# A weight ring of single slots up to block 202 with slots that join earlier, and separate banks for scores and outputs

## The edit

In the order of units, both units of gv now come ahead of mga1, and the GLA products that feed them run one step earlier. The ring stays one of single slots until block 202 (136 before); slots join it at six points, and two lone ones join behind the last scores for one block each. Buffers are moved to make the memory (og_T and q_T, attn, x_res). The scores of an item are in one of two banks, its compressed scores in a bank of their own half, and its outputs in another; two semaphores (`scores_read`, `on_stored`) stand for the shared one.

```diff
--- before.py
+++ after.py
@@ -72,7 +72,8 @@
 
 SB = 2048
 Q = 32
-SLOTS, EARLY, LATE = 11, 2, 2
+SLOTS, HOMES = 11, 22
+SLOT_UPPER_W, SLOT_EARLY, SLOT_LATE, SLOT_LOWER, SLOT_SMALL, SLOT_LONE = 11, 12, 14, 16, 18, 20
 SCRATCH = 2048
 
 
@@ -86,8 +87,9 @@
 def unit_table():
 
     table = dict(gq=(J, COL, KT))
-    for name in ("gr", "nq", "mga", "gv", "mgb", "pgla", "pnsa", "wout"):
-        table |= {f"{name}{u}": (J, COL, KT) for u in range(U)}
+    for name in ("gr0", "gr1", "nq0", "nq1", "mga0", "gv0", "gv1", "mga1", "mgb0", "mgb1", "pgla0", "pgla1", "pnsa0",
+                 "pnsa1", "wout0", "wout1"):
+        table[name] = (J, COL, KT)
     for n in range(FFN):
         width = min(COL, (D_FF - n * J * COL) // J)
         table |= {f"fg{n}": (J, width, KT), f"fu{n}": (J, width, KT)}
@@ -100,9 +102,8 @@
 OWN = [(name, b) for name in UNITS for b in range(UNIT_BLOCKS[name])]
 
 
-KV = {name: n for n, name in enumerate(["gk0", "gk1", "kc", "vc", "ks", "kw", "vs", "vw",
-                                        *(f"nsa{i}" for i in range(ITEMS))])}
 KV_STREAM = ["gk0", "gk1", "kc", "vc", "ks", "kw", "vs", "vw"]
+KV = {name: n for n, name in enumerate(KV_STREAM)}
 KV_BLOCKS = COL * KT // SB
 STEPS = len(KV_STREAM) * KV_BLOCKS
 
@@ -163,30 +164,32 @@
 
 
 LAST_KV = PLACE["kv", STEPS - 1]
-SINGLES = LAST_KV + SLOTS + EARLY + LATE
+SINGLES = LAST_KV + 80
 SINGLES -= (len(ORDER) - SINGLES) % 2
 PAIRS = (len(ORDER) - SINGLES) // 2
 TAIL_PAIRS, PIECE = 3, (2, 2, 2, 2, 1, 1, 1, 1)
 PIECE_FROM = [sum(PIECE[:i]) for i in range(len(PIECE))]
-
-
-DOUBLE_OF = {**{slot: slot // 2 for slot in range(SLOTS)}, **{SLOTS + i: 6 + i // 2 for i in range(EARLY + LATE)}}
-LOWER_DOUBLE, SMALL_DOUBLE, DOUBLE_SLOTS = 8, 9, 10
+DOUBLE_SLOTS = 10
+LAST_SCORES = OWN_STEPS + 2 * NSA_LEAD + NSA_EACH * (ITEMS - 2) + 1
+
+
+JOINS = {LAST_BLOCK["gv1"]: (SLOT_EARLY, SLOT_EARLY + 1), LAST_BLOCK["gv1"] + 4: (SLOT_SMALL,),
+         LAST_BLOCK["hidden"]: (SLOT_LATE, SLOT_LATE + 1), PLACE["kv", STEPS - 3]: (SLOT_LOWER,),
+         LAST_KV: (SLOT_UPPER_W, SLOT_LOWER + 1, SLOT_SMALL + 1),
+         PLACE["own", LAST_SCORES]: (SLOT_LONE, SLOT_LONE + 1)}
 
 
 def place_blocks():
 
 
 
-    free, held = deque((s, 0) for s in range(SLOTS)), [0] * (SLOTS + EARLY + LATE)
+    free, held = deque((s, 0) for s in range(SLOTS)), [0] * HOMES
     places, done = [], 0
     for n in range(SINGLES):
         while not free:
-            free.append((places[done][0], done + 1))
-            if done == LAST_BLOCK["gv1"]:
-                free.extend((SLOTS + i, done + 1) for i in range(EARLY))
-            if done == LAST_BLOCK["hidden"]:
-                free.extend((SLOTS + EARLY + i, done + 1) for i in range(LATE))
+            if places[done][0] < SLOT_LONE:
+                free.append((places[done][0], done + 1))
+            free.extend((s, done + 1) for s in JOINS.get(done, ()))
             done += 1
         slot, after = free.popleft()
         places.append((slot, held[slot], after))
@@ -200,10 +203,10 @@
 def place_pairs():
 
 
-    freed = {LOWER_DOUBLE: LAST_KV + 1, SMALL_DOUBLE: LAST_KV + 1, DOUBLE_OF[SLOTS - 1]: LAST_KV + 1}
+    freed = {}
     for n, (slot, _, _) in enumerate(PLACES):
-        d = DOUBLE_OF[slot]
-        freed[d] = max(freed.get(d, 0), n + 1)
+        if slot < SLOT_LONE:
+            freed[slot // 2] = n + 1
     order, held, places = sorted(freed, key=lambda d: (freed[d], -d)), {d: 0 for d in freed}, []
     for m in range(PAIRS):
         d = order[m % DOUBLE_SLOTS]
@@ -214,8 +217,6 @@
 
 
 PAIR_PLACES = place_pairs()
-SMALL_FIRST = next(m for m, (d, _, _) in enumerate(PAIR_PLACES) if d == SMALL_DOUBLE)
-
 
 def after_unit(name):
 
@@ -269,19 +270,20 @@
         root_junk = sb("root_junk", P, 1)
         chunk_off = sb("chunk_off", P, GF, NCH)
         R_GATE_B, R_GATE_A = region(4 * K), region(4 * K)
-        og_T = sb("og_T", P, KT, T)
-        q_T = sb("q_T", P, KV_HEADS, GROUP, T)
+        R_OG = region(8 * K)
+        og_T, q_T = at("og_T", (P, KT, T), R_OG), at("q_T", (P, KV_HEADS, GROUP, T), R_OG + 4 * K)
 
         R_SMALL, R_GLA_R = base[0], region(4 * K)
         gla_r, gate_a, gate_b = (at(n, (P, U, COL), r) for n, r in
                                  (("gla_r", R_GLA_R), ("gate_a", R_GATE_A), ("gate_b", R_GATE_B)))
         r_gate = at("r_gate", (P, COL), R_GATE_A)
         staged = at("staged", (P, U, COL), R_GATE_B)
+        attn = sb("attn", P, NT, GLA_HEADS * T)
         gla_mask = sb("gla_mask", P, CONSTS["gla_mask"])
+        assert base[0] - R_SMALL == 8 * K
         w2_sb = sb("w2_sb", P, 2, 2, HD)
         rs_b = sb("rs_b", P, SEQ)
         q_dec = sb("q_dec", P, GF, T)
-        attn = sb("attn", P, NT, GLA_HEADS * T)
         hid = sb("hid", P, CMP_HIDDEN)
         R_HID = region(K)
         hid_gate, diag = at("hid_gate", (P, CMP_HIDDEN), R_HID), at("diag", (P, NT, P), R_HID)
@@ -297,10 +299,11 @@
         R_X, R_GK, R_B, R_LOG, R_KSW = (region(s * K) for s in (16, 8, 8, 8, 8))
         assert base[0] <= nc.sbuf_usable_end, (base[0], nc.sbuf_usable_end)
 
-        double = [at(f"double{i}", (P, 2 * SB), r) for i, r in enumerate(
-            [R_RING + 16 * K * d for d in range(6)] + [R_GK, R_X, R_LOWER, R_SMALL])]
-        R_SLOTS = [R_RING + 8 * K * i for i in range(SLOTS)] + [r + 8 * K * i for r in (R_GK, R_X) for i in range(2)]
-        ring += [at(f"ring{s}", (P, SB), R_SLOTS[s]) for s in range(SLOTS, SLOTS + EARLY + LATE)]
+        R_SLOTS = [r + 8 * K * i for r in (*(R_RING + 16 * K * d for d in range(6)), R_GK, R_X, R_LOWER, R_SMALL)
+                   for i in range(2)] + [R_OG, R_KSW]
+        assert R_W == R_SLOTS[SLOT_UPPER_W]
+        double = [at(f"double{d}", (P, 2 * SB), R_SLOTS[2 * d]) for d in range(DOUBLE_SLOTS)]
+        ring += [at(f"ring{s}", (P, SB), R_SLOTS[s]) for s in range(SLOTS, HOMES)]
 
         ring_lo = [at(f"ring_lo{s}", (P, SB), r, F32R) for s, r in enumerate(R_SLOTS)]
         h_tok = at("h_tok", (P, NT, D), R_X)
@@ -337,9 +340,9 @@
 
         act_T = at("act_T", (P, KT_FF, T), R_GATE_A)
         merged = at("merged", (P, U, COL), R_OWN)
-        x_res = at("x_res", (P, U, COL), R_KSW + 4 * K)
+        x_res = at("x_res", (P, U, COL), R_LOG + 4 * K)
         m_T = at("m_T", (P, KT, T), R_LOG)
-        x1 = at("x1", (P, U, COL), R_LOG + 4 * K)
+        x1 = x_res
         f_T = at("f_T", (P, KT, T), R_KSW)
         y = at("y", (P, U, COL), R_KSW + 4 * K)
         g_fin = at("g_fin", (P, U, COL), R_UPPER)
@@ -355,13 +358,13 @@
         names = """first_landed0 first_landed1 xT_tile0 xT_tile1 first_w_hi first_w_lo first_h_hi first_h_lo const_landed own_T_landed xT_landed0 xT_landed1 xT_landed2 xT_landed3 own_ready h_lo_ready xres_landed y_gained y_scaled xT_zeroed pool_zeroed dve_zeroed act_zeroed par_landed x_landed0 x_landed1 ws_landed gate_landed
             masks_landed gla_mask_landed gains_landed w2_landed out_stored
             hid_zeroed attn_zeroed keep_ones keep_ready block_done acc_stored0 acc_stored1
-            kv_done kv_stored0 kv_stored1 tp_ready tp_stored0 tp_stored1 dve_step act_step
+            kv_done scores_read on_stored kv_stored0 kv_stored1 tp_ready tp_stored0 tp_stored1 dve_step act_step
             hi_ready lo_ready kv_half_done h_hi_ready lr_hi_ready lr_lo_ready squares_ready folded ws_ready ms_ready root_ready rs_ready
             ms_in_ready ones_ready diag_ready attn_ready
             nega_ready ln_ready b_ready factor_ready own_exp k_dec_ready r_gate_ready
             flat_ready hid_gate_ready sumsq_gla nmax_ready p_exp p_ready pv_done
             merged_ready sumsq_ffn sigmoid_ready sumsq_out y_ready""".split()
-        S = {n: ctx.enter_context(nc.semaphore(n)) for n in names + [f"landed{s}" for s in range(SLOTS + EARLY + LATE)] + [
+        S = {n: ctx.enter_context(nc.semaphore(n)) for n in names + [f"landed{s}" for s in range(HOMES)] + [
             f"pair_landed{d}" for d in range(DOUBLE_SLOTS)] + [f"piece_landed{i}" for i in range(len(PIECE))] + [f"half_landed{i}" for i in range(1, 2 * HALVED)]}
         block = ctx.enter_context(nc.Block())
 
@@ -375,6 +378,14 @@
         def tp_stored(name):
 
             return S[f"tp_stored{TP[name] % 2}"], TP[name] // 2 + 1
+
+        def scores_of(i):
+
+            return kv_bank[i % 2][0][:, :], kv_bank[0][1][:, 0:NCMP]
+
+        def output_bank():
+
+            return kv_bank[1][1][:, 0:P]
 
         def kv_stored(name):
 
@@ -456,7 +467,7 @@
                 sp.dma_start(h_tok[:, t, :], x_all[t]).then_inc(S[f"x_landed{t}"], 16)
             sp.dma_start(w2_sb[:, :, :, :], w2).then_inc(S["w2_landed"], 16)
 
-            sp.wait_ge(S["kv_done"], ITEMS)
+            sp.wait_ge(S["pv_done"], ITEMS)
             sp.dma_start(x_res[:, :, :], x_own).then_inc(S["xres_landed"], 16)
             sp.wait_ge(S["y_ready"], 1)
             sp.dma_start(out[:, (U - 1) * COL:], y[:, U - 1, :]).then_inc(S["out_stored"], 16)
@@ -472,6 +483,10 @@
```

(41 more changed lines are left out.)

## The computation

```python
def block(x):                                   # SEQ 256, D 2048, one layer, fp32
    h = rms_norm(x, g_mix)
    z = h @ w_in                                # gq, gk, gv, gr, glr, nq, nkv, ngate, mgate
    log_a = log_sigmoid(glr @ w_gla_gate + b) / 16
    # GLA: 4 heads, chunks of 64, decayed state carried from chunk to chunk
    attn = where(causal, (gq*exp(b)) @ (gk*exp(-b)).T, 0)
    o_gla = rms_norm(attn @ gv + q_dec @ state) * silu(gr)
    # NSA: 16 query heads, 4 kv heads; three branches, gated per head
    k_cmp, v_cmp = compress(k_c), compress(v_c)             # 15 compressed positions
    o_nsa = g0 * softmax(q k_cmp) v_cmp + g1 * softmax(q k_s) v_s + g2 * softmax(q k_w) v_w
    merged = sigmoid(mga) * (o_gla @ w_proj_gla) + sigmoid(mgb) * (o_nsa @ w_proj_nsa)
    x = x + merged @ w_out
    h = rms_norm(x, g_ffn)
    x = x + (silu(h @ w_gate) * (h @ w_up)) @ w_down        # D_FF 5632
    return rms_norm(x, g_final)
```

## The kernel as it stood

| | |
|---|---|
| median of 3 runs | 833.2 us (833.16 to 833.98) |
| the profiled execution | 830.97 us, span 829.1 us |
| spans of the working cores | 827.8 to 829.1 us |
| spans of the idle partners | 761.2 to 771.1 us |
| TensorE busy | 759.1 us (92%) |
| GpSimd busy | 254.7 us (31%) |
| DMA | 331.29 MB, mean 400 GB/s |
| chain that ended last | TensorE 64%, DMA 31% |

### Profiler output for the unedited kernel

The page is one execution under the profiler, slowest core; times in us unless marked ns, Lnnn a source line. Parts: engine busy times, 40 slices in busy tenths (PEclk is TensorE's granted clock), DMA queues, the critical chain, the costliest instruction groups (busy, mean ns, idle before and its releaser), DMA issues.

```text
span 829.1 us, 9599 instructions; the slowest of 8 cores (761.2 to 829.1 us)
## 1 busy us (share of the span) xinstructions
PE 759.1 (92%) x4156; PEld 391.0 (47%) x4156; DVE 202.2 (24%) x312; ACT 145.1 (18%) x215; POOL 254.7 (31%) x245
## 2 busy tenths in 40 slices
PE   8999999999999999999999999999777787877776
PEld 6956665757767765556344433333222222422221
DVE  7734654222253132331333120100000000000000
ACT  7422542111111122321232100100000000000000
POOL 8753444332233333442311122222112112211300
PEclk9999999999999999999999999999999999999999
DMA  8999999988879999999999999999999999999995
GB/s 308 395 419 397 428 401 389 398 318 335 336 259 379 386 380 365 396 426 426 423 432 429 430 431 430 431 430 431 430 431 430 431 430 431 430 430 433 430 426 242
DMA packets 35908, 331.29 MB, mean 400 GB/s; under 512 B 4117, under 2 KB 4629, under 8 KB 7322
## 3 DMA queue, kind: packets, MB, share of 16 engines
q0 software_dynamic: 33120, 323.50, 94.2%
q1 hardware_dynamic: 2170, 5.86, 1.9%
q10 hardware_dynamic: 576, 1.31, 0.5%
HBM read 330.13 MB, written 0.52 MB: 399 GB/s over the span
## 4 chain that ended last, share of the span: by engine, by line
PE 64%; DMA 31%; DVE 2%; issue 2%; ACT 1%; POOL 0%; POOLq 0%; ACTq 0%
PE bank L645 34%; DMA double<-wpairs,par 25%; PE bank L692 15%; PE bank L681 5%; DMA double<-wtail,par 5%; PE bank L797 2%; PE bank L708 2%; PE bank L835 1%; PE bank L860 1%; DMA x_T<-x_rows,par 1%; PE bank L585 1%; PE bank L845 1%; PE bank L783 0%; PE bank L857 0%; PE bank L755 0%
## 5 line engine op out<-in xcount | busy, mean ns | idle before, releaser
L486 POOL DMA_INDIRECT ring<-wstream,par x134 | 143.9, 1074 | 219.4 <-PE bank L692 119.3
L645 PE MATMUL bank<-double,f_T 128*64 128x512 f32 (+1 forms) x768 | 159.5, 561 | 32.6 <-DMA double<-wpairs,par 32.6
L546 POOL DMA_INDIRECT double<-wpairs,par x83 | 82.1, 989 | 295.2 <-PE bank L645 230.8
L645 PE MATMUL bank<-ring,h_own_T 128*64 128x512 f32 x576 | 128.7, 596 | 1.8 <-DVE h_own_T L1392 1.8
L645 PEld LDWEIGHTS bank<-double,f_T 128*64 128x64 f32 x768 | 53.9, 136 | 133.5 <-issue 89.8
L1418 DVE TENSOR_TENSOR ring_lo<-ring,w_hi 128x1024 fp32r<-128x1024 f32 x63 | 76.9, 1225 | 148.8 <-ACT w_hi L1080 145.6
L1080 ACT ACTIVATE w_hi<-ring 128x1024 fp32r<-128x1024 f32 x62 | 65.3, 1057 | 232.1 <-PE bank L692 166.9
L692 PE MATMUL bank<-h_hi,w_hi 128*128 128x256 f32 x376 | 102.0, 289 | 2.0 <-DVE h_lo L1337 2.0
L692 PE MATMUL bank<-h_hi,ring_lo 128*128 128x256 f32 x376 | 99.6, 283 | 1.5 <-issue 0.9
L645 PE MATMUL bank<-double,act_T 128*64 128x512 f32 x352 | 80.8, 599 | 20.9 <-DMA double<-wpairs,par 19.8
L692 PE MATMUL bank<-h_lo,w_hi 128*128 128x256 f32 x376 | 99.5, 283 | 0.4 <-issue 0.4
(11 more groups left out here) (202 smaller groups left out, 561.4 us busy)
## 6 DMA issues: line engine op xcount, KB each, us to landing
ring<-wstream,par POOLq DMA_INDIRECT x134, 15.6
h_tok<-x_all SPq DMA_DIRECT2D x2, 1024.0 KB, 16.1
double<-wpairs,par POOLq DMA_INDIRECT x83, 39.1
ring<-wfirst ACTq DMA_DIRECT2D x2, 256.0 KB, 4.3
ring<-wfirst ACTq DMA_DIRECT2D x1, 512.0 KB
h_own_T<-own_rows SPq DMA_DIRECT2D x1, 512.0 KB, 10.0
ws<-wsmall SPq DMA_DIRECT2D x1, 512.0 KB, 15.7
w_gate_sb<-w_gate SPq DMA_DIRECT2D x1, 512.0 KB, 18.9
```

The source lines that it names most:

```text
L486: nc.gpsimd.indirect_dma_start(ring[PLACES[n][0]][:, :], None, stream_rows, every_row, element_offset=(n - HALVED) * P * SB, bounds_check= ...
L546: nc.gpsimd.indirect_dma_start(double[d][:, :], None, pair_rows, bass.IndirectOffsetOnAxis(ap=row_index[:, 0:1], axis=0), element_offset=m ...
L645: end = nc.tensor.matmul(acc_of(name)[j * T:(j + 1) * T, 0:width], stationary(name, k, j), w[:, i * width:(i + 1) * width], start=k == 0 a ...
```

## A guess before measuring

The ring bounds the kernel before 360 us, then the bytes left for saturated DMA engines. Gain 7.0 - 0.8 - 1.3 = 4.9 us, giving 828.3 us, range 825.5 to 832.0.

## Timing with the edit

New time over old: 0.9972, so close to no change.

| | before | after |
|---|---|---|
| median, 22 runs each | 832.47 us | 830.11 us |
| ratio, 95% interval | | 0.9972 [0.9959, 0.9984] |
| profiled execution, span | 829.1 us | 826.0 us |
| spans of the working cores in it | 827.8 to 829.1 us | 824.9 to 826.0 us |

The kernel became faster by 0.28% (2.4 us, by the interval 1.3 to 3.4 us). The forecast was 4.9 us.

A forecast was written before the change was run, and what follows sets the result against it.

The forecast's parts named there:

- the main mechanism: From 296 to 360 us: gv1's two slots join near 296 us, not 341, filling a transfer shortfall of 7.0 us.
- the ramp: At the start of the stretch to be filled, 1.3 us of the gain stays lost, an estimate.
- Slots that join later: Ring slots joining after gv1's, the two lone ones too, meet a saturated queue and add nothing.
- The waits that the new banks remove: They lie where TensorE idles 3.2 us in 160, off the path.
- The cost of single blocks: Some 66 more blocks move as singles, at 429 GB/s instead of 431: 0.5% of 160 us, 0.8 us back.
- The way to the slower side that was named: At block 202 the first pair waits, the queue runs dry by 4.87 us; 837 us in all, slower 0.09.
- The other danger named: gv's products wait for u_T, one part of the slower outcome of 837 us; slower 0.09.

The follow-up runs named there:

- the second set of runs: The full change, unaltered, timed again against the kernel before on the same chip as other experiments: 830.65 us, ratio 0.9967 [0.9948, 0.9986].

## Afterwards

### Why the forecast had the main mechanism right, two steps wrong and the size at twice

The change made the kernel 0.28% faster (832.47 to 830.11 us, ratio 0.9972 [0.9959, 0.9984]), where 4.9 us or 0.6% were forecast. The direction was right, and the gain was sized at twice what it is. The time itself came closer than the gain, partly by luck: the kernel before measured 832.47 us beside the change and not the 833.2 us that the forecast started from.

**The main cause of the gain** is that the DMA engines become saturated 45 us earlier and stay so. The forecast said that unit gv1 ends four steps sooner, that its two ring slots join near 296 us instead of 341, and that the idle DMA time from there to 360 us is filled. The trace shows just this: three gathers 0.27 us apart at 296 us, and 420 GB/s instead of 383 from 296 to 360 us, 5.5 us of transfers brought forward (7.0 less 1.3 for the ramp was forecast, 5.7). Both figures are core 1's, which had the largest shortfall; the other three working cores bring 4.2 to 5.2 us forward. The ramp of 1.3 us was an estimate, and on core 1 the rows leave about 1.5 us of the 7.0 unfilled. The old order of units put back into the changed kernel takes all of the gain away and more: 374 GB/s from 296 to 341 us, ratio 1.0017 [1.0008, 1.0026].

**Slots that join later were said to add nothing. That step was wrong**, and the full change hid it, since it has both parts. That the sum took no harm from it is luck: the kernel that was timed had the slots. With the new order of units alone, on the ring of before with its 15 slots and its pairs from block 136, the same lead was won (419 GB/s instead of 374) and then lost: the ring was full, GpSimd waited 8.82 us for the first pair's memory, and from 390 to 400 us only 247 GB/s moved instead of 419. Its ratio is 1.0001 [0.9985, 1.0017]. The forecast saw that the queue was saturated in the kernel before and took that as a property of the stretch. It came from the number of blocks ahead: as long as TensorE is the slower side, being further ahead needs room to be ahead in. The long single ring is that room. With pairs from block 146 the changed kernel falls to 362 GB/s at 440 to 460 us and loses 1.4 us on the working cores. The later slots and the length of the single ring were not tried apart from each other, so how the 2.8 us between the new order alone and the full change (829.1 and 826.3 us on the working cores) divide among them is open.

**The waits that the new banks remove were put off the path. Wrong too.** With the old banks put back, TensorE idles 3.7 us from 400 to 480 us instead of 0.95, the rate there is 418 GB/s instead of 426, and the working cores' gain shrinks from 3.2 to 2.0 us (measured on two chips, each against the kernel before). TensorE was not on the path of before in that stretch, but the lead makes it so: full slots come free at its pace.

**The cost of single blocks was sized at 0.8 us and is 1.1 us**: 427 GB/s instead of 430 over 160 us. With 50 more single blocks, to block 252, 560 to 680 us moves 427 GB/s instead of 431, and the working cores take 1.2 us longer. With pairs from block 146 the rate from 480 to 560 us is back at 431 GB/s. So it is the size of the gathers, as forecast, and only the term was too small. The Trainium skill (DMA: Bandwidth & Descriptors, Where 436 GB/s comes from) puts the ceiling of the 16 ports at 435 GB/s, and says that for transfers from HBM a limit of about 358 GB/s for each core binds below it. The trace agrees with the ceiling: the long stretches of pairs, 400 to 560 us and 560 to 800 us before, move 430 and 431 GB/s. The 358 GB/s do not hold here, where the other core of each pair has its gathers out of bounds; the measurement decides.

**The end does not come forward as far as the bytes.** The forecast took one microsecond of transfers moved forward for one microsecond of time. By 560 us the lead of core 1 is 5.5 - 1.1 = 4.4 us, but the last piece lands 3.1 us earlier. The chain of waits, before and then after, gives the landing as the end of the transfer:

```profile
781.00 40.49 DMA double<-wtail,par
821.49 0.04 issue
821.54 1.10 PE bank L645 x4
```

```profile
776.49 41.93 DMA double<-wtail,par
818.42 0.04 issue
818.47 1.10 PE bank L660 x4
```

and the DMA share in tenths and the rate from 808 to 824 us in 40 slices of 0.4 us, before and then after, show how the transfers end:

```profile
DMA  9999999999999999999999996755543100000000
GB/s 389 451 451 410 430 430 410 430 471 389 389 451 430 379 420 451 399 430 399 410 379 430 389 389 266 287 215 215 225 174 143 41 20 0 0 0 0 0 0 0
```

```profile
DMA  8999999999975555543111000000000000000007
GB/s 369 481 420 410 410 430 389 440 399 399 379 317 236 205 215 215 205 205 143 61 51 61 31 31 20 0 0 0 0 0 0 0 0 0 0 0 0 0 0 287
```

The share leaves 9 at 817.6 us before and at 812.4 us after, 5.2 us earlier. From there to the landing of the last piece it takes 3.9 us before (to 821.49 us) and 6.0 us after (to 818.42 us), 2.1 us longer. A digit 0 stands for less than a tenth, so that one of 16 engines can still be at work under it; the row of rates shows it, with 20 to 61 GB/s over the last 2.4 us after the change. The engines finish further apart, and the last one sets the time. On the other three working cores the way from the last 9 to the landing is 3.6 to 3.9 us before and 4.7 to 5.4 us after, so 1.1 to 1.5 us are lost. The Trainium skill (DMA: Bandwidth & Descriptors, Why a DMA increments its semaphore by 16 and not by 1) says that a transfer is spread over the engines, which finish independently, and that it has landed only when all of them have; the slow fall agrees.

The experiments divide by this. In the three whose queue ran short once behind 380 us (the new order alone, pairs from block 146, the old banks) the same way takes 3.2 to 4.0 us on every working core but one (4.9). In those with the long single ring that stays saturated it takes 5.1 to 5.9 us (the full change again), 4.4 to 5.2 us (singles to block 252, three cores) and 4.7 to 5.0 us (the old order of units, which wins no lead and still ends slowly). That the engines drift apart while the queue never runs short, and meet again when it does, would fit most of this, but it is only argued: the kernel before was saturated from 360 us on, on core 1 at least, and still had a short fall, the profile does not tell the engines apart, and no run changed this by itself. That many gathers of single blocks do it would fit as well, but for the old banks. The 2.1 us on core 1 are measured, their cause stays open.

**The slowest core.** The metric takes the slowest of eight. In the second set of runs the median working core gained 3.2 us (829.5 to 826.3), the slowest one 2.55 us (831.15 to 828.6), 0.6 us less. With 11 executions of the changed kernel this is not clear of noise. In the profiled execution of that set the slow core had fallen 1.8 MB behind another by 140 us, long before the stretches that the change is about.

So the sum for core 1 is: 5.5 us of transfers brought forward from 296 to 360 us, 1.1 us back for single blocks, some 0.8 us more from the stretches not counted and from rounding, 2.1 us lost as the engines finish unevenly, 3.1 us, by which the last piece lands earlier. On the other three working cores it lands 3.0, 2.9 and 1.9 us earlier. The metric gained 2.4 and 2.9 us in the two sets of runs.

**The way to the slower side that was named** was a queue run dry where pairs take over at block 202. The wait is there, the dry queue is not. In the full change GpSimd waits 11.37 us for TensorE before the first pair:

```profile
541.52 0.99 POOL L561 DMA_INDIRECT double<-wpairs,par  x1 [11.37 <-PE bank L660]
```

But the queue outlasts it, and 429 GB/s move from 540 to 560 us. At blocks 136 and 146, earlier in the kernel, the same wait did empty it (247 GB/s from 390 to 400 us and 362 from 440 to 460 us). The other danger named, that gv's products wait for u_T, did not come either: TensorE is busy all of the 96 us from 200 to 296 us.

### What to carry to other kernels

A DMA queue that is saturated in the profile is so for the look-ahead it has now. Before a buffer is said to add nothing, count the blocks that will be ahead after the change and ask in which stretch the compute engine is still the slower side: there each block of lead needs a slot, small slots that return one by one keep it, and each wait of the compute engine becomes a wait of the transfers. Where the transfers are the slower side, use the larger ones. Try an early win and the room to keep it together: here the new order alone is worth nothing, the ring, the slots and the banks without it cost 0.17%, and all together gain 2.4 us.

### What the runs showed of the hardware

- Indirect gathers of 128 rows of 8 KB move 427 GB/s back to back over 120 and 160 us (425 to 428 in stretches of 20 us, and 429 in one of the kernel before), of 16 KB 430 or 431, with the queue full in both cases. A difference of 1% was expected to be half that.
- The engines of one core finish the last transfers unevenly: from the last slice at 90% or more to the last landing it takes 3.2 to 6.0 us, longest in the full change.
- With the slots full, an idle time of TensorE of 3.76 us, followed by some 7 us at the lower granted clock (0.50), was followed some 20 us later by 40 us at 339 to 349 GB/s instead of 427, on one core in one execution.
